# Sums of the second feed-forward weights: made on GpSimd between its weight loads instead of on VectorE

## Chip, cores and metric

One Trainium2 chip, all eight cores, each with one sequence of the batch and the whole set of weights. The metric is the device time in microseconds of the slowest core, as the median of several executions.

## What is computed

A two-layer trunk over x of 8 x 4096 x 1024. What matters here is the feed-forward part of each layer:

```python
for l in range(DEPTH):
    h = rms_norm(x, norm1_g[l])
    ...
    x = x + jnp.einsum('bsc,cd->bsd', mix, w_out[l])
    h = rms_norm(x, norm2_g[l])
    f = jnp.square(jax.nn.relu(jnp.einsum('bsd,df->bsf', h, w_ff1[l])))
    x = x + jnp.einsum('bsf,fd->bsd', f, w_ff2[l])
return rms_norm(x, final_g)
```

D_MODEL is 1024 and the hidden width is 4096. The mixer between the two norms (gating, convolution, output projection) is not touched.

## The kernel before

Each core works through 4096 positions in four blocks of 1024, and through both layers for each block: eight stages, i = 0 to 7, layer i % 2 (LI is 2). In a stage come the input projection, the convolution and gating, the output projection, and then the feed-forward part in four quarters q = 0 to 3 of the hidden width, each with a first product (W1) and a second product (W2). Activations lie in SBUF as channels by positions; both weight matrices are in bf16.

Many of these products are made in the manner of Strassen and Winograd: a 2 x 2 product of blocks with seven block products in place of eight. It needs sums of quadrants of the weights: s1 = a21 + a22, s2 = s1 - a11, s3 = a11 - a21, s4 = a12 - s2, each 128x2048 in SBUF. s1 and s2 fill a weight slot named ("s1", q) for W1 and ("s2", q) for W2; s3 is written over a21; s4 goes into the slot ("t", q), half 0 for W1 and half 1 for W2. W1 is multiplied so in the quarters 1 to 3 of each stage (`seven_main`, products p1 to p7, `multiply` at line 584). W2 is multiplied so in the quarters 0 to 2 of the stages i >= 2 (`second_main`, products x1 at line 657, x2 at 668, x5 at 678, x6 at 687, the others at 584).

The sums of W1 are made in the stages 0 and 1 and those of W2 in the stages 2 and 3 (`sums_made`), once per layer. SyncE stores each of them to HBM (`keep_made`), and later stages load them.

Each engine runs its own program in a fixed order that is written out, with semaphore waits between them:

- TensorE's order of the products of a quarter q is `seven_main(q)` and then, for W2, x1 and x2, then x6(0), x7(0), x5(0), x6(1) and so on. `sums_in` waits for the sum that a product needs. In front of x6 of a quarter 1 or 2 stand the last products of W1 and the first of W2.
- VectorE (`vector_program`) makes in `seven_sums`, for each of the four j of a quarter: c11 (an addition from PSUM, line 1487, and a square at line 1490 with both operands in SBUF), three sums of F for W2's products (`f_sum`, line 1481, both operands in SBUF), c21 (line 1496), c12 (line 1503), the fourth sum of F, c22 (line 1509). Those of c11's first half, c21, c12 and c22 read PSUM and SBUF. Behind c22 of j = 1, 2, 3 and behind the loop stands `weight_sum(i, 2, q, k)` (line 1423). In quarter 0 the four calls stand among `ff1_mul` and `tile_sum` in the loop over hc. The additions to X are at line 1543. Before the feed-forward part VectorE adds the output projection to X (line 1394), adds squares (`sq_add`, line 1244) and applies the norm (`norm_h`, line 1234).
- ScalarE copies and squares between the products.
- GpSimd (`pool_program`) issues the weight loads in the order of `fills_of(i)`: per quarter 1 or 2 in the stages 2 and 3 it is w1 half 0, s1, w1 half 1, t, w2 half 1, w2 half 0, and no load for s2, since that is made. There are eight slots of 1 MB, taken in turn. A load waits in `slot_free` until the products that read the slot's last content are done, and its store to HBM too. Line 1847 issues the loads of kept weights, line 1839 those of s4. Waits stand in GpSimd's own queue, so what is behind a waiting load waits too. In its start-up it makes a few masks (lines 1783 to 1808, and 1800 for the gating weights).
- SyncE loads x, moves the convolution's data through HBM and stores the kept weights.

Of the kernel before, what the change touches and what calls it, by code (L numbers as in the profile page):

```python
# [11 lines left out]
ALU = mybir.AluOpType  # L12
# [32 lines left out]
def second_in_seven(i, q):  # L45
    return i >= LI and q <= 2


def sums_made(i, which):
    return i < LI if which == 1 else LI <= i < 2 * LI  # L50
# [44 lines left out]
def slot_of(i, *fill):  # L95
    return PLACE[(i, fill)] % SLOTS
# [82 lines left out]
def slot_free(on, i, *fill):  # L179
    prior = fill_before(i, *fill)  # L180
    if prior is not None:
        on.wait_ge(*done_with(*prior))
        if stored(*prior):
            on.wait_ge("ws%d" % slot_of(i, *fill), *prior)


def build_once(known):
# [116 lines left out]
    def half(slot, k):  # L304
        return W[:, slot, 4 * k:4 * k + 4, :].rearrange("p a b -> p (a b)")
# [67 lines left out]
    def tensor_program():  # L373
# [188 lines left out]

        def sums_in(i, which, q, k):
            if sums_made(i, which):
                on.wait_ge("sums", i, which, q, k)
            elif k == 4:
                on.wait_ge("%s%d" % ("wz"[which - 1], slot_of(i, "t", q)), i, which, q)
            elif k == 3:
                weights_in(i, "w%d" % which, q, 1)
            else:  # L570
                weights_in(i, "s%d" % which, q)
# [647 lines left out]
    def vector_program():  # L1219
# [181 lines left out]
            dve.tensor_tensor(out=Fb[:, tt, hc, :], in0=bank(ff1_bank[(i, 0, tt, hc)]),  # L1401
                              in1=relu_slots[HC_ORDER.index(hc) % 4], op=ALU.mult).then_inc(*C.tick("f", i, 0, tt, hc))

        def weight_sum(i, which, q, k):
            s0, s1 = slot_of(i, "w%d" % which, q, 0), slot_of(i, "w%d" % which, q, 1)
            ss, st = slot_of(i, "s%d" % which, q), slot_of(i, "t", q)
            on.wait_ge("w%d" % s1, i, ("w%d" % which, q, 1))
            a11, a12, a21, a22 = half(s0, 0), half(s0, 1), half(s1, 0), half(s1, 1)
            if k == 1:
                slot_free(on, i, "s%d" % which, q)  # L1410
                out, in0, in1, op = half(ss, 0), a21, a22, ALU.add
            elif k == 2:
                on.wait_ge("w%d" % s0, i, ("w%d" % which, q, 0))
                on.wait_ge("sums", i, which, q, 1)
                out, in0, in1, op = half(ss, 1), half(ss, 0), a11, ALU.subtract
            elif k == 3:
                on.wait_ge("sums", i, which, q, 1)
                out, in0, in1, op = a21, a11, a21, ALU.subtract
            else:
                slot_free(on, i, "t", q)  # L1420
                on.wait_ge("sums", i, which, q, 2)
                out, in0, in1, op = half(st, which - 1), a12, half(ss, 1), ALU.subtract
            dve.tensor_tensor(out=out, in0=in0, in1=in1, op=op).then_inc(*C.tick("sums", i, which, q, k))

        def tile_sum(i, k):
            def quarter(k, tt):
# [82 lines left out]
            dve.tensor_tensor(out=v, in0=bank(seven_bank[("a", i, q, j)]), in1=v, op=ALU.add).then_inc(*C.tick("sum", "c22", i, q, j))  # L1509

        def seven_sums(i, q):
            second, made = second_in_seven(i, q), second_in_seven(i, q) and sums_made(i, 2)
            for j in range(4):
                c11(i, q, j)
                if j and second:
                    f_sum(i, q, 3, j - 1)
                    f_sum(i, q, 2, j - 1)
                    f_sum(i, q, 1, j - 1)
                if j:
                    c21(i, q, j - 1)  # L1520
                c12(i, q, j)
                if j and second:
                    f_sum(i, q, 4, j - 1)
                c22(i, q, j)
                if made and j >= 1:
                    weight_sum(i, 2, q, j)
            if made:
                weight_sum(i, 2, q, 4)
            if not second:
                c21(i, q, 3)  # L1530

# [94 lines left out]
        for i in range(NL):  # L1626
# [93 lines left out]
            for hc in range(4):  # L1720
                ff1_mul(i, 1, hc)
                if hc < 3:
                    tile_sum(i, (3, 2, 4)[hc])
                if second_in_seven(i, 0):
                    if hc:
                        for k in (3, 2, 1, 4):
                            f_sum(i, 0, k, hc - 1)
                    if sums_made(i, 2):
                        weight_sum(i, 2, 0, hc + 1)
            if second_in_seven(i, 0):  # L1730
                for k in (3, 2, 1, 4):
                    f_sum(i, 0, k, 3)
            for q in range(3):
                if second_in_seven(i, q):
                    second_sums(i, q)
                else:
                    for k in range(16):
                        ff2_add(i, q, k // 8, k % 8)
                        if q == 0 and k == 1:
                            tile_sum(i, 1)  # L1740
                        if sums_made(i, 1) and k >= 9 and k % 2:
                            weight_sum(i, 1, q + 1, (k - 7) // 2)
                seven_sums(i, q + 1)
            for dco in range(8):
                if more and dco < 4:
# [27 lines left out]
    def pool_program():  # L1773
# [18 lines left out]
        def consts():  # L1792
# [3 lines left out]
            for j in range(PH):  # L1796
# [6 lines left out]
                                     channel_multiplier=-PH)  # L1803
                w.then_inc(*(C.tick("wmq", j) if j < PH - 1 else C.tick("wm")))

        gp.memset(SEL[:], 0.0).then_inc(*C.tick("sz"))
        on.wait_ge("sz")
        gp.affine_select(out=SEL[:].rearrange("p (c j) -> p c j", j=PH), in_=SEL[:].rearrange("p (c j) -> p c j", j=PH),
# [2 lines left out]
        for i in range(NL):  # L1811
            l = i % LI
            for fill in fills_of(i):
                if fill[0] == "tap":
                    continue
                s = slot_of(i, *fill)
                if i == 0 and fill == ("wi", 2):
                    masks()
                    on.wait_ge("x06", 0)
                    for kc in range(8):  # L1820
                        gp.dma_start(out=W[:, s:s + 2, kc, :],
                                     in_=w_in[kc * 128:(kc + 1) * 128, 1024:2048].rearrange("p (a c) -> p a c", a=2)).then_inc(*C.dma("wk%d" % kc, 0))
                    on.wait_ge("x17", 0)
                if i == 0 and fill[0] == "wi" and fill[1] >= 2:
                    continue
                if fill[0] in ("s1", "s2") and sums_made(i, int(fill[0][1])):
                    continue
                if fill[0] == "t" and i < LI:
                    continue
                slot_free(on, i, *fill)  # L1830
                if fill == ("wo", 0):
                    on.wait_ge("spread3", i)
                elif fill == ("w1", 0, 1):
                    on.wait_ge("gather3", i)
                if fill[0] == "t":
                    q = fill[1]
                    if q:
                        on.wait_ge("ws%d" % slot_of(l, *fill), l, fill)
                        gp.dma_start(out=half(s, 0), in_=std[l, q, 0]).then_inc(*C.dma("w%d" % s, i, 1, q))
                    if second_in_seven(i, q) and not sums_made(i, 2):  # L1840
                        on.wait_ge("ws%d" % slot_of(LI + l, *fill), LI + l, fill)
                        gp.dma_start(out=half(s, 1), in_=std[l, q, 1]).then_inc(*C.dma("z%d" % s, i, 2, q))
                    continue
                if i >= LI:
                    made = LI + l if stored(LI + l, fill) and i >= 2 * LI else l
                    on.wait_ge("ws%d" % slot_of(made, *fill), made, fill)
                    gp.dma_start(out=tapflat(s), in_=wbd[l, KEPT_NO[fill]]).then_inc(*C.dma("w%d" % s, i, fill))  # L1847
                    continue
                src = src_of[fill[0]](l, fill).rearrange("(kc p) c -> p kc c", p=128)
                gp.dma_start(out=W[:, s, :, :], in_=src).then_inc(*C.dma("w%d" % s, i, fill))  # L1850
                if i == 0 and fill == ("wi", 0):
                    consts()


    def sync_program():
# [51 lines left out]
        def keep_made(i, which, q, name):  # L1907
            l, s = i % LI, slot_of(i, *name)
            if name[0] == "t":
                on.wait_ge("sums", i, which, q, 4)  # L1910
                sp.dma_start(out=std[l, q, which - 1], in_=half(s, which - 1)).then_inc(*C.dma("ws%d" % s, i, name))
            elif name[0] == "s1" or name[0] == "s2":
                on.wait_ge("sums", i, which, q, 2)
                sp.dma_start(out=wbd[l, KEPT_NO[name]], in_=tapflat(s)).then_inc(*C.dma("ws%d" % s, i, name))
            elif which == 1:
                on.wait_ge("sums", i, which, q, 3)
                sp.dma_start(out=wbd[l, KEPT_NO[name]], in_=tapflat(s)).then_inc(*C.dma("ws%d" % s, i, name))
            else:
                on.wait_ge("sums", i, which, q, 3)
                sp.dma_start(out=wbd[l, KEPT_NO[name]][:, 0:2048], in_=half(s, 0)).then_inc(*C.dma("ws%d" % s, i, name))  # L1920

        def out_store(i, tt, hf):
# [156 lines left out]
```

## Time and profile before

| | |
|---|---|
| median of 3 runs | 2694.93 us (2689.31 to 2822.95) |
| the profiled execution | 2695.15 us, span of its slowest core 2693.7 us |
| spans of the eight cores | 2675.7 to 2693.7 us |
| mean granted clock of TensorE | 0.983 to 0.989 of full |
| TensorE, VectorE, ScalarE, GpSimd busy | 2552.0, 1771.8, 1151.8, 150.3 us |

The profile is of core 2, the slowest. A row of a group of instructions gives line, engine, operation, output and inputs, count, busy time and mean duration. Idle time stands in brackets with what ended it. An engine's busy time does not tell how much of it lies on the path that sets the end.

### The profile page before, as it was taken

To read this page: it belongs to the slowest core of one execution; us is meant where nothing else is said; L and a number is where in the kernel's file an instruction comes from. 1 tells how busy PE (TensorE), PEld (TensorE's weight loads), DVE (VectorE), ACT (ScalarE), POOL (GpSimd) and SP (SyncE) were. 2 spreads that over 40 slices of the span, in tenths; PEclk is the share of its full clock that TensorE was granted. 3 is DMA by queue.
4 is the path that set the end of the run, shared out by engine and by line. 5 is a ranking of instruction groups with operands and counts; after the bars stand their busy time and mean duration, and the time that the engine had idled before them with its cause. 6 is when DMAs were issued, how large, how long until landed. Compare 5 with 4: busy or idle time off the path is not lost.

```text
span 2693.7 us, 39782 instructions; the slowest of 8 cores (2675.7 to 2693.7 us)
## 1 busy us (share of the span) xinstructions
PE 2552.0 (95%) x12389; PEld 1202.1 (45%) x12389; DVE 1771.8 (66%) x2856; ACT 1151.8 (43%) x1937; POOL 150.3 (6%) x256
## 2 busy tenths in 40 slices
PE   5899998999899999999999999999999999999997
PEld 1544445444354344544445444454444544454443
DVE  3655567555557886578766776567765677656775
ACT  2542345424445225542445434363443633445324
POOL 2000000000000000000000000000000000000000
PEclk8999999999999999999999999999999999999998
DMA  7799947999463434343446334343444523323322
GB/s 150 202 207 193 188 94 207 209 214 209 170 219 112 155 118 157 106 168 118 173 155 213 133 141 164 104 155 122 168 157 156 209 97 149 141 97 131 141 107 90
DMA packets 156985, 417.43 MB, mean 155 GB/s; under 512 B 9712, under 2 KB 87664, under 8 KB 124656
## 3 DMA queue, kind: packets, MB, share of 16 engines
q0 software_dynamic: 73504, 231.75, 31.1%
q1 hardware_dynamic: 83280, 183.14, 20.7%
q8 instruction: 109, 1.79, 0.3%
q14 instruction: 92, 0.75, 0.1%
HBM read 350.89 MB, written 110.10 MB: 171 GB/s over the span
## 4 chain that ended last, share of the span: by engine, by line
PE 77%; DVE 10%; issue 5%; DMA 4%; ACT 3%; DVEq 0%; POOL 0%; SPq 0%; ACTq 0%; POOLq 0%
PE ps L584 27%; PE ps L741 11%; PE ps L548 7%; PE ps L530 7%; PE ps L490 4%; PE ps L431 4%; PE ps L426 3%; PE ps L459 3%; PE ps L678 2%; DVE H L1234 2%; PE ps L687 2%; PE ps L415 2%; PE ps L668 2%; PE ps L469 2%; DVE X L1543 1%
## 5 line engine op out<-in xcount | busy, mean ns | idle before, releaser
L1543 DVE TENSOR_TENSOR X<-ps,X 128x512 f32<-128x512 f32 x504 | 340.7, 689 | 109.7 <-PE ps L584 67.3
L741 PE MATMUL ps<-F,W 128*128 128x512 bf16 x1792 | 397.8, 382 | 13.8 <-DVE X L1613 13.8
L584 PE MATMUL ps<-H,W 128*128 128x512 bf16 x1536 | 368.7, 379 | 0.0
L1063 ACT ACTIVATE SQ<-ps 128x512 f32<-128x512 f32 x96 | 57.3, 597 | 606.9 <-PE ps L584 606.9
L741 PEld LDWEIGHTS ps<-F,W 128*128 128x128 bf16 x1792 | 176.2, 98 | 229.2 <-issue 21.3
L530 PE MATMUL ps<-MIX,W 128*128 128x512 bf16 x1024 | 229.8, 382 | 14.3 <-DMA MIX<-gad 12.2
L1613 DVE TENSOR_TENSOR X<-ps,X 128x512 f32<-128x512 f32 x224 | 152.4, 688 | 136.6 <-PE ps L741 136.3
L584 PEld LDWEIGHTS ps<-H,W 128*128 128x128 bf16 x1536 | 150.2, 98 | 181.4 <-issue 0.9
L548 PE MATMUL ps<-H,W 128*128 128x512 bf16 x1024 | 225.6, 379 | 2.5 <-DVE H L1234 2.5
L584 PE MATMUL ps<-VN,W 128*128 128x512 bf16 x768 | 197.1, 379 | 0.0
L1847 POOL DMA_DIRECT2D W<-wbd x162 | 85.1, 529 | 1825.6 <-PE ps L584 784.5
L1234 DVE SCALAR_TENSOR_TENSOR H<-X,PV,NSD 128x512 bf16<-128x512 f32 x208 | 146.0, 746 | 46.0 <-ACT NSD L952 46.0
L584 PE MATMUL ps<-GP,W 128*128 128x512 bf16 x672 | 172.4, 379 | 0.5
L530 PEld LDWEIGHTS ps<-MIX,W 128*128 128x128 bf16 x1024 | 100.4, 98 | 136.8 <-issue 21.8
L548 PEld LDWEIGHTS ps<-H,W 128*128 128x128 bf16 x1024 | 99.6, 98 | 125.9 <-issue 9.6
L426 PE MATMUL ps<-H,W 128*128 128x512 bf16 x488 | 126.4, 395 | 16.3 <-DVE H L1234 13.8
L490 PE MATMUL ps<-GP,W 128*128 128x256 bf16 x1024 | 129.5, 275 | 5.1 <-DMA GP<-spd 3.4
L941 ACT ACTIVATE VN<-X 128x512 bf16<-128x512 f32 (+1 forms) x120 | 72.5, 628 | 141.0 <-DVE X L1394 76.5
L1394 DVE TENSOR_TENSOR X<-ps,X 128x512 f32<-128x512 f32 x128 | 83.0, 685 | 64.9 <-PE ps L530 64.6
L1260 DVE TENSOR_TENSOR MIX<-SIG,ps 128x512 bf16<-128x512 f32 x64 | 43.8, 686 | 120.5 <-ACT SIG L973 120.5
L431 PE MATMUL ps<-H,W 128*128 128x512 bf16 x488 | 118.7, 387 | 0.0
L459 PE MATMUL ps<-W,H 128*128 128x512 bf16 x512 | 117.9, 379 | 0.0
(148 smaller groups left out, 3615.3 us busy)
## 6 DMA issues: line engine op xcount, KB each, us to landing
W<-wbd POOLq DMA_DIRECT2D x162, 1024.0 KB, 7.1
wbd<-W SPq DMA_DIRECT2D x56, 1024.0 KB, 11.8
W<-w_ff POOLq DMA_DIRECT2D x32, 1024.0 KB, 27.2
W<-tapd SPq DMA_DIRECT2D x24, 1024.0 KB, 5.2
X<-xT SPq DMA_DIRECT2D x64, 256.0 KB, 12.3
outT<-X SPq DMA_DIRECT2D x16, 1024.0 KB, 4.2
W<-std POOLq DMA_DIRECT2D x30, 512.0 KB, 5.7
MIX<-xT SPq DMA_DIRECT2D x48, 256.0 KB, 7.2
```

The costliest lines, as they stand in the source:

```text
L426: pe.matmul(bank(bv), lhsT=W[:, sv, dc, gi * 128:(gi + 1) * 128], rhs=H[:, dc, tsl(tt)], start=(dc == 0), stop=(dc == 7))
L431: mm = pe.matmul(bank(bg), lhsT=W[:, sg, dc, gi * 128:(gi + 1) * 128], rhs=H[:, dc, tsl(tt)], start=(dc == 0), stop=(dc == 7))
L459: mm = pe.matmul(bank(b), lhsT=H[:, dc, tc * 128:(tc + 1) * 128], rhs=W[:, s, dc, :], start=(dc == 0), stop=(dc == 7))
L490: mm = pe.matmul(o, lhsT=lhs, rhs=GP[:, gi, a, HALO - q:HALO - q + NM], start=(q == 0), stop=(q == NQ - 1))
L530: mm = pe.matmul(bank(b), lhsT=W[:, s, kc, (dco % 4) * 128:(dco % 4 + 1) * 128], rhs=mixv(kc, tt), start=(kc == 0), stop=(kc == 7))
L548: mm = pe.matmul(bank(b), lhsT=W[:, s, dc, (hc % 4) * 128:(hc % 4 + 1) * 128], rhs=H[:, dc, tsl(tt)], start=(dc == 0), stop=(dc == 7))
L584: mm = pe.matmul(bank(b), lhsT=lhs[kc], rhs=rhs[kc], start=start and kc == 0, stop=kc == 3, skip_group_check=True)
L741: mm = pe.matmul(bank(b), lhsT=W[:, s, hc, (dco % 4) * 128:(dco % 4 + 1) * 128], rhs=Fb[:, tt, hc, :], start=first and hc == hcs[0], stop= ...
L1234: dve.scalar_tensor_tensor(out=ho, in0=xa, scalar=pvc(O_G1 if n == "n1" else O_G2, l * 8 + dc), in1=ns, op0=ALU.mult, op1=ALU.mult).then_i ...
L1543: dve.tensor_tensor(out=xs(dco, tt), in0=bank(b), in1=xs(dco, tt), op=ALU.add).then_inc(*done)
L1613: dve.tensor_tensor(out=xs(dco, tt), in0=bank(ff2_bank.get((i, q, tt, dco), 0)), in1=xs(dco, tt), op=ALU.add).then_inc(*C.tick("xf", i, q, ...
L1847: gp.dma_start(out=tapflat(s), in_=wbd[l, KEPT_NO[fill]]).then_inc(*C.dma("w%d" % s, i, fill))
```

## The change

The four sums of W2's quadrants of each made quarter leave VectorE's program: the calls in `seven_sums` and in quarter 0 go, and `weight_sum` keeps only W1. GpSimd gets them as `second_weight_sums`. In quarter 0 they stand where the fill ("s2", 0) is passed over, behind the loads of both halves of W2. For quarter q = 1 and 2 they stand behind the issue of the load of w1 half 0 of quarter q + 1, which comes right after the two loads of quarter q's W2. The one semaphore for all sums becomes two, sums1 (counted by VectorE) and sums2 (counted by GpSimd); TensorE and SyncE wait on the one that belongs.

```diff
         def sums_in(i, which, q, k):
             if sums_made(i, which):
-                on.wait_ge("sums", i, which, q, k)
+                on.wait_ge("sums%d" % which, i, q, k)
...
-        def weight_sum(i, which, q, k):
+        def weight_sum(i, q, k):
...
         def seven_sums(i, q):
-            second, made = second_in_seven(i, q), second_in_seven(i, q) and sums_made(i, 2)
+            second = second_in_seven(i, q)
...
                 c22(i, q, j)
-                if made and j >= 1:
-                    weight_sum(i, 2, q, j)
-            if made:
-                weight_sum(i, 2, q, 4)
...
                         for k in (3, 2, 1, 4):
                             f_sum(i, 0, k, hc - 1)
-                    if sums_made(i, 2):
-                        weight_sum(i, 2, 0, hc + 1)
...
+        def second_weight_sums(i, q):
+            s0, s1 = slot_of(i, "w2", q, 0), slot_of(i, "w2", q, 1)
+            ss, st = slot_of(i, "s2", q), slot_of(i, "t", q)
+            a11, a12, a21, a22 = half(s0, 0), half(s0, 1), half(s1, 0), half(s1, 1)
+            slot_free(on, i, "s2", q)
+            on.wait_ge("w%d" % s1, i, ("w2", q, 1))
+            gp.tensor_tensor(out=half(ss, 0), in0=a21, in1=a22, op=ALU.add).then_inc(*C.tick("sums2", i, q, 1))
+            on.wait_ge("w%d" % s0, i, ("w2", q, 0))
+            on.wait_ge("sums2", i, q, 1)
+            gp.tensor_tensor(out=half(ss, 1), in0=half(ss, 0), in1=a11, op=ALU.subtract).then_inc(*C.tick("sums2", i, q, 2))
+            gp.tensor_tensor(out=a21, in0=a11, in1=a21, op=ALU.subtract).then_inc(*C.tick("sums2", i, q, 3))
+            on.wait_ge("sums2", i, q, 2)
+            gp.tensor_tensor(out=half(st, 1), in0=a12, in1=half(ss, 1), op=ALU.subtract).then_inc(*C.tick("sums2", i, q, 4))
...
+                if fill == ("s2", 0) and sums_made(i, 2):
+                    second_weight_sums(i, 0)
+                    continue
...
                     gp.dma_start(out=tapflat(s), in_=wbd[l, KEPT_NO[fill]]).then_inc(*C.dma("w%d" % s, i, fill))
+                    if fill[0] == "w1" and fill[1] >= 2 and fill[2] == 0 and sums_made(i, 2):
+                        second_weight_sums(i, fill[1] - 1)
                     continue
```

## Rows read from the trace of the kernel before

**Rows 1.** The page: busy time of the engines; the chain that ended last.

```profile
PE 2552.0 (95%) x12389; PEld 1202.1 (45%) x12389; DVE 1771.8 (66%) x2856; ACT 1151.8 (43%) x1937; POOL 150.3 (6%) x256
...
PE 77%; DVE 10%; issue 5%; DMA 4%; ACT 3%; DVEq 0%; POOL 0%; SPq 0%; ACTq 0%; POOLq 0%
```

**Rows 2.** One line's instructions: VectorE's weight sums (ns: least, median, most).

```profile
L1423 DVE TENSOR_TENSOR W<-W x48: 1215/1216/1219, 215.2 to 1307.4; 128x2048 bf16<-128x2048 bf16 x48
```

**Rows 3.** Timeline of TensorE: ends of the compared stretches of i = 2 to 5.

```profile
846.53 2.12 PE L548 MATMUL ps<-H,W 128*128 128x512 bf16 x9 [0.29 <-DVE H L1234]
...
1062.74 0.38 PE L426 MATMUL ps<-H,W 128*128 128x512 bf16 x1 [0.88 <-DVE H L1234]
...
1172.45 2.13 PE L548 MATMUL ps<-H,W 128*128 128x512 bf16 x9 [0.29 <-DVE H L1234]
...
1396.53 0.38 PE L415 MATMUL ps<-VN,ONESB 128*128 128x512 bf16 x1 [1.65 <-ACT VN L941]
...
1503.27 2.12 PE L548 MATMUL ps<-H,W 128*128 128x512 bf16 x9 [0.29 <-DVE H L1234]
...
1710.37 0.38 PE L426 MATMUL ps<-H,W 128*128 128x512 bf16 x1 [0.89 <-DVE H L1234]
...
1820.03 2.13 PE L548 MATMUL ps<-H,W 128*128 128x512 bf16 x9 [0.29 <-DVE H L1234]
...
2037.52 0.38 PE L415 MATMUL ps<-VN,ONESB 128*128 128x512 bf16 x1 [1.65 <-ACT VN L941]
```

**Rows 4.** The same timeline: stops at x2, three of i = 2, one of i = 4.

```profile
881.64 1.87 PE L668 MATMUL ps<-F,W 128*128 128x512 bf16 x4 [3.64 <-DVE X L1543]
...
935.50 0.64 PE L668 MATMUL ps<-F,W 128*128 128x512 bf16 x2 [2.06 <-DVE F L1496]
...
987.75 0.59 PE L668 MATMUL ps<-F,W 128*128 128x512 bf16 x2 [2.06 <-DVE F L1496]
...
1587.65 1.89 PE L668 MATMUL ps<-F,W 128*128 128x512 bf16 x8 [0.65 <-DVE X L1543]
```

**Rows 5.** Groups of instructions of GpSimd: its two widest selects.

```profile
L1800 POOL TENSOR_SCALAR_AFFINE_SELECT WM<-F 32x1024 bf16<-32x1024 f32 x4 | 5.1, 1275 | 0.8 <-DMA F<-pt 0.4
...
L1808 POOL TENSOR_SCALAR_AFFINE_SELECT SEL<-SEL 128x128 bf16<-128x128 bf16 x1 | 0.5, 512 | 0.2 <-POOL SEL L1806 0.2
```

**Rows 6.** Timeline of GpSimd in stage i = 2: its load issues.

```profile
823.15 1.59 POOL L1847 DMA_DIRECT2D W<-wbd  x3 [24.48 <-DMA MIX<-gad]
...
907.12 1.57 POOL L1847 DMA_DIRECT2D W<-wbd  x3 [32.37 <-PE ps L584]
924.04 0.53 POOL L1847 DMA_DIRECT2D W<-wbd  x1 [15.35 <-PE ps L584]
```

**Rows 7.** The loads into W issued from 905 to 935 us.

```profile
DMA to landing us min/median/max: 5.1/7.1/9.7
```

**Rows 8.** Timeline of TensorE: the first x6 of quarter 1, i = 2.

```profile
935.93 1.91 PE L687 MATMUL ps<-U,W 128*128 128x512 bf16 x4
```

**Rows 9.** Timeline of VectorE in quarter 1 of i = 2, within `seven_sums`.

```profile
912.40 0.69 DVE L1490 SCALAR_TENSOR_TENSOR F<-SQ 128x512 bf16<-128x512 f32 x1
913.01 0.42 DVE L1481 TENSOR_TENSOR U<-F 128x512 bf16<-128x512 bf16 x1
...
914.21 0.68 DVE L1496 TENSOR_TENSOR F<-ps,NSD 128x512 bf16<-128x512 f32 x1
915.05 0.69 DVE L1503 TENSOR_TENSOR SIG<-ps,SIG 128x512 f32<-128x512 f32 x1 [0.16 <-PE ps L584]
```

**Rows 10.** Timeline of VectorE ahead of the feed-forward part of i = 2.

```profile
836.80 0.68 DVE L1244 TENSOR_TENSOR U<-U,SQ 128x512 f32<-128x512 f32 x1
837.40 1.41 DVE L1234 SCALAR_TENSOR_TENSOR H<-X,PV,NSD 128x512 bf16<-128x512 f32 x2
```

**Rows 11.** Timeline of TensorE: sixteen matmuls behind a long and a short stop.

```profile
712.28 6.15 PE L741 MATMUL ps<-F,W 128*128 128x512 bf16 x16 [8.26 <-DVE X L1613]
...
1374.43 3.61 PE L741 MATMUL ps<-F,W 128*128 128x512 bf16 x16 [2.37 <-DVE X L1613]
```

More of the change, by code:

```diff
@@ L1402, in ff1_mul @@
                               in1=relu_slots[HC_ORDER.index(hc) % 4], op=ALU.mult).then_inc(*C.tick("f", i, 0, tt, hc))
-        def weight_sum(i, which, q, k):
-            s0, s1 = slot_of(i, "w%d" % which, q, 0), slot_of(i, "w%d" % which, q, 1)
-            ss, st = slot_of(i, "s%d" % which, q), slot_of(i, "t", q)
-            on.wait_ge("w%d" % s1, i, ("w%d" % which, q, 1))
+        def weight_sum(i, q, k):
+            s0, s1 = slot_of(i, "w1", q, 0), slot_of(i, "w1", q, 1)
+            ss, st = slot_of(i, "s1", q), slot_of(i, "t", q)
+            on.wait_ge("w%d" % s1, i, ("w1", q, 1))
             a11, a12, a21, a22 = half(s0, 0), half(s0, 1), half(s1, 0), half(s1, 1)
             if k == 1:
-                slot_free(on, i, "s%d" % which, q)
+                slot_free(on, i, "s1", q)
                 out, in0, in1, op = half(ss, 0), a21, a22, ALU.add
             elif k == 2:
-                on.wait_ge("w%d" % s0, i, ("w%d" % which, q, 0))
-                on.wait_ge("sums", i, which, q, 1)
+                on.wait_ge("w%d" % s0, i, ("w1", q, 0))
+                on.wait_ge("sums1", i, q, 1)
                 out, in0, in1, op = half(ss, 1), half(ss, 0), a11, ALU.subtract
             elif k == 3:
-                on.wait_ge("sums", i, which, q, 1)
+                on.wait_ge("sums1", i, q, 1)
                 out, in0, in1, op = a21, a11, a21, ALU.subtract
@@ L1420, in weight_sum @@
                 slot_free(on, i, "t", q)
-                on.wait_ge("sums", i, which, q, 2)
-                out, in0, in1, op = half(st, which - 1), a12, half(ss, 1), ALU.subtract
-            dve.tensor_tensor(out=out, in0=in0, in1=in1, op=op).then_inc(*C.tick("sums", i, which, q, k))
+                on.wait_ge("sums1", i, q, 2)
+                out, in0, in1, op = half(st, 0), a12, half(ss, 1), ALU.subtract
+            dve.tensor_tensor(out=out, in0=in0, in1=in1, op=op).then_inc(*C.tick("sums1", i, q, k))
         def tile_sum(i, k):
@@ L1741, in vector_program @@
                         if sums_made(i, 1) and k >= 9 and k % 2:
-                            weight_sum(i, 1, q + 1, (k - 7) // 2)
+                            weight_sum(i, q + 1, (k - 7) // 2)
                 seven_sums(i, q + 1)
@@ L1909, in keep_made @@
             if name[0] == "t":
-                on.wait_ge("sums", i, which, q, 4)
+                on.wait_ge("sums%d" % which, i, q, 4)
                 sp.dma_start(out=std[l, q, which - 1], in_=half(s, which - 1)).then_inc(*C.dma("ws%d" % s, i, name))
             elif name[0] == "s1" or name[0] == "s2":
-                on.wait_ge("sums", i, which, q, 2)
+                on.wait_ge("sums%d" % which, i, q, 2)
                 sp.dma_start(out=wbd[l, KEPT_NO[name]], in_=tapflat(s)).then_inc(*C.dma("ws%d" % s, i, name))
             elif which == 1:
-                on.wait_ge("sums", i, which, q, 3)
+                on.wait_ge("sums%d" % which, i, q, 3)
                 sp.dma_start(out=wbd[l, KEPT_NO[name]], in_=tapflat(s)).then_inc(*C.dma("ws%d" % s, i, name))
             else:
-                on.wait_ge("sums", i, which, q, 3)
+                on.wait_ge("sums%d" % which, i, q, 3)
                 sp.dma_start(out=wbd[l, KEPT_NO[name]][:, 0:2048], in_=half(s, 0)).then_inc(*C.dma("ws%d" % s, i, name))
```

## Prediction

> **What bounds the kernel now.** I read the page's first and fourth parts first. TensorE is busy 95% of the span and carries 77% of the chain that ended last; VectorE is busy 66% and carries 10%; GpSimd is busy 6%, nearly all of it in issuing loads [rows 1]. So TensorE is the bound, and VectorE matters only in the places where TensorE stops for it. The reader is to look for those places next to the moved work, and then for what shares a resource with it on its new engine.
>
> **What is removed.** VectorE's line for weight sums has 48 instructions of 1216 ns [rows 2]: 24 for the first weights (stages i = 0 and 1), which stay, and 24 for the second (i = 2 and 3, quarters 0, 1, 2, four each), which go. 24 x 1.216 = 29.2 us of busy time. What that is worth on the path is read by setting the stages that make these sums against the stages of the same layer that load them ready-made; all else in them is the same. From the first stop for H in the feed-forward part to the first wait of the next stage, i = 2 takes 1062.74 - 846.53 = 216.2 us, and i = 4 takes 1710.37 - 1503.27 = 207.1. For the other layer, i = 3 takes 1396.53 - 1172.45 = 224.1 and i = 5 takes 2037.52 - 1820.03 = 217.5 [rows 3]. The difference, 9.1 + 6.6 = 15.7 us, is what VectorE's 24 instructions cost the end. It is visible where TensorE begins the second product of a quarter (line 668): it stops 3.64 and 2.06, 2.06 us for VectorE in i = 2, and 0.65 us at the same place of i = 4 [rows 4]; behind each stop the first matmuls also run slower. So the part removed gives at most 15.7 us, 0.6% of the time. Nothing in this change can therefore bring 2%, which is about what a measurement of this kernel can tell from no change.
>
> **What is added.** GpSimd gets 24 instructions over 128x2048 bf16 with two operands in SBUF. The trace has none such. Its nearest rows are selects with one operand: 32x1024 in 1275 ns, 128x128 in 512 ns [rows 5]. Per column and operand that is 1.245 ns by the long one alone, or (1275 - 512) / 896 = 0.85 ns by the slope. If the second operand is free, 2048 columns take 2 x 1.275 = 2.55 us, the low end; if each operand is read in turn, 2 x 2048 x 0.85 = 3.5 us to 2 x 2048 x 1.245 = 5.1 us, the high end. I take 4.3, the middle of the last two, since both operands have to be read. Four make 17.2 us a block, in six blocks.
>
> **Where they run.** In the quarters 1 and 2 GpSimd issues three loads at 907.12 (the two halves of the second weights and the next quarter's first), and now the sums behind them [rows 6]. The first load lands 5.1 us later at the earliest, 7.1 in the middle [rows 7], so a block starts at about 912.3 and is done at 929.5. TensorE first needs a sum at 935.93 [rows 8], where VectorE had delayed it; the second sum, the one it wants, is there by 921. Queued behind the block on GpSimd are the load of 924.04 [rows 6] and the two after it; they move by some 7 us and are wanted only when the next quarter's first products start, over 20 us later. SyncE's three stores of the sums wait for them too and slide by a few us, with nothing urgent behind them. So the wait for the results costs 0, and even at 5.1 us an instruction the fourth sum would be there at 932.7. In quarter 0 the sums follow the three loads of 823.15 [rows 6]: landing of the second at 829, four sums until 848 or so, needed after 880. That is 0 as well, and the two loads behind it are for quarter 1.
>
> **What it does to VectorE.** The two engines now both read SBUF operands at once. VectorE's instructions here are of two kinds: those with one operand in PSUM, and those with both in SBUF (the square at line 1490, the four sums of F at line 1481, the norm at line 1234, the addition at line 1244) [rows 9, 10]. Per round of 6 us a quarter has five of the second kind and four of the first. No row shows a GpSimd instruction that reads SBUF beside one of the second kind, so the price is bounded from both sides. Low end: they do not touch each other, 0 (below nothing it cannot go, as a second reader makes no instruction shorter). High end: one excludes the other for a whole instruction. I take the high end, as the nearest case in structure is two engines asking for one reader, and I find nothing in the rows that would let the slow one yield midway. This is the step on which all hangs.
>
> The Trainium skill, page "SBUF — State Buffer", section "Who interferes with whom", says that a VectorE instruction with two SBUF inputs contends with a GpSimd instruction that reads SBUF, and that the lock is held for the full instruction. No row of this trace shows it. By that rule the sum is the forecast's; without it, it would be the first rival's. The page "GPSIMD Engine Reference", section 3.1, has 4497 ns for a two-input add of 2048 fp32 columns, and by it a block would last 18.0 us in place of 17.2, an estimate.
>
> Laid out for quarter 1 of i = 2, with 4.3 us a sum: the square at 912.40 waits until 916.6 (4.2 lost), then each of the next three sums of F gets through between two GpSimd sums, and waits about 4.3 for the next one. VectorE has done at 931.4 what it had done at 914.3: 17 us. It had only small idle gaps to absorb that (0.16 to 1.0 us at a time), and TensorE waits for it after at most 1 us, as the banks and c22's sum go round every product. Less the stops that VectorE's own sums had caused (15.7 / 6 = 2.6), plus the clock: after a stop of 8.26 us sixteen matmuls took 6.15 us, after 2.37 they took 3.61 [rows 11], so 2.5 more. That is 17 - 1 - 2.6 + 2.5 = 16 us a block. If VectorE instead keeps the reader through a run of such instructions and GpSimd gets it only in VectorE's other work, it loses 4.2 + 3 x 2.9 = 12.9, absorbs 2 in its gaps, has smaller clock losses of 2 in sum: 12.9 - 2 - 2.6 + 2 = 10. Four blocks: 40 to 64. Quarter 0 falls on the norm at 836.80 to 847 [rows 10], where VectorE is without a gap and TensorE's next matmuls wait for it: 0.9 + 4.3 + 4.3 = 9.5 lost, less 1 of slack, plus 2 of clock, less the 2.6 to 4.4 that it had cost: 6 to 8 a block, 12 to 15 for two. Sum: +52 to +79, middle +65.
>
> The profiled execution takes 2695.15 us for a span of 2693.7, and the median of the runs is 2694.93, so both bases agree. Forecast: 2695 + 65 = **2760 us**.
>
> **The rivals.** (1) No exclusion: GpSimd's sums run beside all of VectorE's work. For it speaks that VectorE's instructions all keep the same time beside GpSimd's load issues, as 1215 to 1219 ns for 48 sums [rows 2]; against it, that those issues read no operands. Then the 15.7 us come back and nothing is added: 2695 - 16 = 2679 us. It is the side of faster; it decides when a square at line 1490 keeps 0.69 us within a GpSimd sum. (2) They share the reader piecewise: VectorE's instructions with two SBUF operands run at half speed within the 17.2 us of a block. These take some 40% of VectorE's time (five of nine, 0.35 to 0.6 us each), so about 5 us are lost a block against 4.9 removed: 2695 to 2715, say 2705 us. (3) The results come late: GpSimd needs over 7.8 us a sum, the fourth is not there when the quarter's last kind of product wants it, and TensorE waits. From the rows of its selects that is far off; at 9 us, without any exclusion, it would cost 4 x (9 - 7.8) = 5 us in each of four blocks, less the 16: 2699 us.
>
> **How the numbers follow.** Forecast's case 0.60. With sums of 2.55 us, 1.75 us less each, 16 of them in quarters 1 and 2 and 6 that hit the norm in quarter 0, its +52 would be +14, or 2709; with 5.1 us its +79 would be +97, or 2792. No exclusion 0.23, piecewise 0.14, late results 0.03. The range goes from the first rival, with its few us of spread, to the forecast's upper end: 2676 to 2790. The likeliest case alone has 2709 to 2790. Over 2% slower is above 2749, some three quarters of the forecast's case, 0.46; within 2% is the rest of it with all rivals, 0.53; faster by over 2% has no mechanism, 0.01.
>
> **What would show it.** Right: GpSimd shows 24 new instructions of 3.5 to 5.1 us, and VectorE's square and F sums among them last 3 to 5 us in place of 0.4 to 0.7, or show idle time of that length in front; TensorE gets stops of several us inside the seven products of quarters 1 and 2 of i = 2 and 3 alone, and a low granted clock behind them; stages i = 4 to 7 keep their lengths. Wrong: if VectorE's instructions keep their durations, line 668's stops shrink to 0.4 to 0.7 us and i = 2 takes as long as i = 4, rival 1 holds; if they double, rival 2. If TensorE waits at the second product for GpSimd's sums, it is rival 3.

## The result and the profile after

The changed kernel takes 1.0237 times as long as the one before, 95% interval 1.0196 to 1.0277: on 2694.93 us that is +64 us (53 to 75), against the +65 of the forecast. Of both kernels some executions were disturbed, which lifts the medians over all runs (2755.88 us after, 2758.3 before), so only the ratio, made without those, is used. The profiled execution took 2762.11 us, its slowest core 2761.0.

The page of the kernel after, its first part and its chain, beside [rows 1]:

```profile
PE 2547.4 (92%) x12163; PEld 1202.2 (44%) x12389; DVE 1823.2 (66%) x2832; ACT 1153.4 (42%) x1937; POOL 251.4 (9%) x280
...
PE 77%; DVE 10%; issue 5%; DMA 4%; ACT 3%; DVEq 0%; POOL 0%; SPq 0%; ACTq 0%; POOLq 0%
```

VectorE lost 24 instructions of 1.216 us, 29.2 us in all, and yet its busy time rose by 51.4 us. So instructions that stayed became longer, by some 80 us in sum. The chain's shares don't tell of it at all: they are the same to the percent. GpSimd gained 101 us for its 24 sums. They stand in four groups:

```profile
L1810 POOL TENSOR_TENSOR W<-W 128x2048 bf16<-128x2048 bf16 x6 | 25.9, 4316 | 0.0
L1812 POOL TENSOR_TENSOR W<-W 128x2048 bf16<-128x2048 bf16 x6 | 25.9, 4312 | 0.0
L1809 POOL TENSOR_TENSOR W<-W 128x2048 bf16<-128x2048 bf16 x6 | 25.4, 4228 | 0.9
L1806 POOL TENSOR_TENSOR W<-W 128x2048 bf16<-128x2048 bf16 x6 | 24.3, 4057 | 26.6 <-DMA W<-wbd 26.6
```

They take 4.06 to 4.32 us on average, where 4.3 had been taken. Now quarter 1 of i = 2, where [rows 9] were read. First GpSimd's timeline, then VectorE's, then TensorE's:

```profile
918.63 4.06 POOL L1806 TENSOR_TENSOR W<-W 128x2048 bf16<-128x2048 bf16 x1 [3.55 <-DMA W<-wbd]
922.83 4.31 POOL L1809 TENSOR_TENSOR W<-W 128x2048 bf16<-128x2048 bf16 x1
927.11 4.23 POOL L1810 TENSOR_TENSOR W<-W 128x2048 bf16<-128x2048 bf16 x1
931.29 4.22 POOL L1812 TENSOR_TENSOR W<-W 128x2048 bf16<-128x2048 bf16 x1
```

```profile
919.07 4.16 DVE L1490 SCALAR_TENSOR_TENSOR F<-SQ 128x512 bf16<-128x512 f32 x1
923.16 4.27 DVE L1481 TENSOR_TENSOR U<-F 128x512 bf16<-128x512 bf16 x1
927.53 4.08 DVE L1481 TENSOR_TENSOR U<-U,F 128x512 bf16<-128x512 bf16 x1
931.53 4.26 DVE L1481 TENSOR_TENSOR F<-F 128x512 bf16<-128x512 bf16 x1
935.72 0.68 DVE L1496 TENSOR_TENSOR F<-ps,NSD 128x512 bf16<-128x512 f32 x1
936.32 0.67 DVE L1503 TENSOR_TENSOR SIG<-ps,SIG 128x512 f32<-128x512 f32 x1
936.92 0.41 DVE L1481 TENSOR_TENSOR GP<-F,U 128x512 bf16<-128x512 bf16 x1
```

```profile
938.08 1.86 PE L584 MATMUL ps<-GP,W 128*128 128x512 bf16 x4 [13.08 <-DVE RT L1509]
939.74 1.91 PE L584 MATMUL ps<-VN,W 128*128 128x512 bf16 x4
```

The reader is to lay the first two over each other. Four of VectorE's instructions, those with both operands in SBUF, take 4.1 to 4.3 us in place of 0.69 and 0.42, and each ends 0.3 to 0.5 us behind the end of a GpSimd sum (922.7, 927.1, 931.3, 935.5). The fourth sum of F, at 936.92 with GpSimd done, takes 0.41 again. TensorE meanwhile ran out of work and stopped for 13.08 us; the same stop stands in the three other blocks (13.15, 13.23 and 13.09 us). Behind it four matmuls take 1.86 us where 1.03 is usual. The granted clock of these stretches:

```profile
918.00:935.00 17.00, 6.95 (x32) 2.96 (x31) 16.55 (x6) 3.67 (x7) 16.22 (x4) 0.81 0.51 213
935.00:938.00 3.00, 0.00 (x0) 0.00 (x0) 3.00 (x6) 0.82 (x2) 0.52 (x1) 0.50 0.43 175
938.00:950.00 12.00, 11.87 (x46) 5.02 (x48) 8.83 (x17) 7.83 (x15) 1.10 (x2) 0.83 0.23 82
```

The columns are the stretch and its length, the busy time (and instructions) of TensorE, its weight loads, VectorE, ScalarE and GpSimd, and then the clock, the DMA share and GB/s. The clock is at 0.50, the lower of its two levels (1.2 GHz), at the end of the stop, and 0.83 on average over the 12 us behind it.

In quarter 0 the norm is hit, as [rows 10] had let expect:

```profile
834.53 3.65 DVE L1244 TENSOR_TENSOR U<-U,SQ 128x512 f32<-128x512 f32 x1
838.10 8.99 DVE L1234 SCALAR_TENSOR_TENSOR H<-X,PV,NSD 128x512 bf16<-128x512 f32 x2
```

```profile
847.23 0.58 PE L548 MATMUL ps<-H,W 128*128 128x512 bf16 x1 [4.86 <-DVE H L1234]
```

And the second product's start in a later quarter, beside [rows 4], has the short stop of the stages without sums:

```profile
957.25 1.89 PE L668 MATMUL ps<-F,W 128*128 128x512 bf16 x8 [0.65 <-DVE X L1539]
```

To set runs against each other I use two stretches. S2 is stage i = 2, from the output projection's first stop in one stage to that of the next; S3 is i = 3, from there to the first stop at the next square sums (line 415). Both are read off TensorE's timeline. First the kernel before (the end of its S3 is the 1396.53 of [rows 3]), then the kernel after:

```profile
814.10 2.10 PE L530 MATMUL ps<-MIX,W 128*128 128x512 bf16 x9 [0.26 <-DVE MIX L1385]
...
1140.09 2.10 PE L530 MATMUL ps<-MIX,W 128*128 128x512 bf16 x9 [0.26 <-DVE MIX L1385]
```

```profile
811.83 2.10 PE L530 MATMUL ps<-MIX,W 128*128 128x512 bf16 x9 [0.25 <-DVE MIX L1385]
...
1172.58 2.10 PE L530 MATMUL ps<-MIX,W 128*128 128x512 bf16 x9 [0.26 <-DVE MIX L1385]
...
1440.42 5.28 PE L741 MATMUL ps<-F,W 128*128 128x512 bf16 x16 [2.03 <-DVE X L1609]
...
1464.19 0.38 PE L415 MATMUL ps<-VN,ONESB 128*128 128x512 bf16 x1 [1.64 <-ACT VN L941]
```

Before they last 326.0 and 256.4 us. After they last 360.8 and 291.6 us, +34.8 and +35.2, together 70 us. The spans differ by 67.3. The rest is 2.3 us less ahead of S2, 4.3 more between the end of S3 and stage i = 4 (2.5 of it a wait for the convolution's data; whether the change has a part in it is not shown) and 4.7 less behind. S3 has a scatter of its own: the sixteen matmuls at line 741 near its end take 3.61 us in some runs and 5.3 in others, as here ([rows 11] has 3.61). So less than 2 us in S3 says little.

A mark inside the stages tells what quarter 0 has of the loss: the stop at line 584 behind the first x6 of quarter 0, before GpSimd begins on quarter 1. First before, then after:

```profile
887.70 1.02 PE L584 MATMUL ps<-U,W 128*128 128x512 bf16 x4 [0.95 <-DVE X L1543]
...
1211.99 1.02 PE L584 MATMUL ps<-U,W 128*128 128x512 bf16 x4 [1.17 <-DVE X L1543]
```

```profile
894.37 1.02 PE L584 MATMUL ps<-U,W 128*128 128x512 bf16 x4 [1.16 <-DVE X L1539]
...
1252.62 1.02 PE L584 MATMUL ps<-U,W 128*128 128x512 bf16 x4 [1.17 <-DVE X L1539]
```

From the start of its stretch the mark comes after 73.6 and 71.9 us before, and after 82.5 and 80.0 after: +8.9 and +8.1. The other 53 us of the 70 belong to the four blocks of quarters 1 and 2, 13 each.

### The profile page after: what moved, and what is told of

Same layout as the page of the kernel before. It is cut to its first block, busy times and chain, and to the rows that moved or that the text cites. A ratio compares the mean times of both kernels' runs of the same rounds, so it can differ in the third digit from the quotient of the medians.

```text
span 2761.0 us, 39558 instructions; the slowest of 8 cores (2740.0 to 2761.0 us)
## 1 busy us (share of the span) xinstructions
PE 2547.4 (92%) x12163; PEld 1202.2 (44%) x12389; DVE 1823.2 (66%) x2832; ACT 1153.4 (42%) x1937; POOL 251.4 (9%) x280
## 4 chain that ended last, share of the span: by engine, by line
PE 77%; DVE 10%; issue 5%; DMA 4%; ACT 3%; DVEq 0%; POOL 0%; SPq 0%; ACTq 0%; POOLq 0%
PE ps L584 27%; PE ps L741 11%; PE ps L548 8%; PE ps L530 7%; PE ps L490 4%; PE ps L431 3%; PE ps L459 3%; PE ps L426 3%; DVE H L1234 2%; PE ps L678 2%; PE ps L415 2%; PE ps L687 2%; PE ps L668 2%; PE ps L469 1%; PE ps L657 1%
## 5 line engine op out<-in xcount | busy, mean ns | idle before, releaser
L584 PE MATMUL ps<-H,W 128*128 128x512 bf16 x1498 | 365.5, 381 | 2.0
L548 PE MATMUL ps<-H,W 128*128 128x512 bf16 x1000 | 230.4, 386 | 19.2 <-DVE H L1234 17.5
L1234 DVE SCALAR_TENSOR_TENSOR H<-X,PV,NSD 128x512 bf16<-128x512 f32 x208 | 161.1, 818 | 49.4 <-ACT NSD L952 49.4
L426 PE MATMUL ps<-H,W 128*128 128x512 bf16 x484 | 121.7, 385 | 16.6 <-DVE H L1234 13.8
L584 PEld LDWEIGHTS ps<-GP,W 128*128 128x128 bf16 x672 | 65.4, 98 | 136.0 <-issue 59.9
L584 PEld LDWEIGHTS ps<-VN,W 128*128 128x128 bf16 x768 | 75.0, 99 | 95.8 <-issue 9.7
## 6 DMA issues: line engine op xcount, KB each, us to landing
X<-xT SPq DMA_DIRECT2D x64, 256.0 KB, 13.1
```

The source lines that it names most:

```text
L426: pe.matmul(bank(bv), lhsT=W[:, sv, dc, gi * 128:(gi + 1) * 128], rhs=H[:, dc, tsl(tt)], start=(dc == 0), stop=(dc == 7))
L548: mm = pe.matmul(bank(b), lhsT=W[:, s, dc, (hc % 4) * 128:(hc % 4 + 1) * 128], rhs=H[:, dc, tsl(tt)], start=(dc == 0), stop=(dc == 7))
L584: mm = pe.matmul(bank(b), lhsT=lhs[kc], rhs=rhs[kc], start=start and kc == 0, stop=kc == 3, skip_group_check=True)
L1234: dve.scalar_tensor_tensor(out=ho, in0=xa, scalar=pvc(O_G1 if n == "n1" else O_G2, l * 8 + dc), in1=ns, op0=ALU.mult, op1=ALU.mult).then_i ...
```

## The experiments

The theory: a reading GpSimd instruction holds every VectorE instruction with two SBUF operands until it ends, one gets through in between, and TensorE waits for VectorE. The rivals: the waits and late loads that the new order puts on GpSimd; GpSimd's activity or writes as such; a sharing by bytes. Each experiment changes the kernel after, except where it says otherwise.

**The sums left out.** All but 16 of the 2048 columns of the second weights' sums are left out; order, waits and stores stay.

```diff
-            a11, a12, a21, a22 = half(s0, 0), half(s0, 1), half(s1, 0), half(s1, 1)
+            a11, a12, a21, a22 = (half(s, k)[:, 0:16] for s in (s0, s1) for k in (0, 1))
...
```

> GpSimd's 24 instructions are cut from 2048 to 16 columns, so most of the second weights' sums is left out; waits, stores and loads stay. Both theories (VectorE is held by a reading GpSimd instruction; or the loss comes from waits and late loads that the move brought) see VectorE's sums gone. Holding theory: nothing is held any more, and stages i = 2 and 3 take as long as 4 and 5, which is 15.7 us under the kernel before: ratio 0.994. Waits theory: the order and the waits on GpSimd are still there, so a good part of the 66 us stays: ratio above 1.005.

Ratio 0.9933 (0.9914 to 0.9953); S2 is 317.0 and S3 248.1 us, 9.0 and 8.3 under before. The order and the waits on GpSimd cost nothing, and 17.3 us is what VectorE's own sums had cost (15.7 was read from [rows 3]).

**The sums in pieces.** The same work, cut into 512 columns.

```diff
+            def pieces(k, out, in0, in1, op):
+                for n in range(4):
+                    c = slice(n * 512, (n + 1) * 512)
+                    o = gp.tensor_tensor(out=out[:, c], in0=in0[:, c], in1=in1[:, c], op=op)
+                o.then_inc(*C.tick("sums2", i, q, k))
...
```

> Each of GpSimd's sums is cut into four instructions of 512 columns, the same bytes and the same total time (about 1.1 us each, 17 us a block). Theory that VectorE is held for one whole GpSimd instruction and then gets through once: in the 17 us of a block sixteen of VectorE's instructions with two SBUF operands get through in place of four, each waiting about 0.5 to 1 us, so the stop of 13.1 us in each of four blocks shrinks to 4 to 7 us in sum and the time falls to 2700 to 2725 us (ratio 1.002 to 1.011). Theory that the two share a reader by bytes, or that only the total work of GpSimd counts: stops and time stay as with whole sums, ratio 1.02.

Ratio 1.0115 (1.0097 to 1.0132), S2 339.7 and S3 271.1 us: half of the loss is gone by the ratio, and more by the stretches (28 us are left of 70), with the work unchanged. VectorE's timeline in quarter 1 of i = 2:

```profile
918.97 1.28 DVE L1490 SCALAR_TENSOR_TENSOR F<-SQ 128x512 bf16<-128x512 f32 x1
920.17 1.37 DVE L1481 TENSOR_TENSOR U<-F 128x512 bf16<-128x512 bf16 x1
921.64 1.19 DVE L1481 TENSOR_TENSOR U<-U,F 128x512 bf16<-128x512 bf16 x1
922.75 1.37 DVE L1481 TENSOR_TENSOR F<-F 128x512 bf16<-128x512 bf16 x1
924.05 0.68 DVE L1496 TENSOR_TENSOR F<-ps,NSD 128x512 bf16<-128x512 f32 x1
924.65 0.67 DVE L1503 TENSOR_TENSOR SIG<-ps,SIG 128x512 f32<-128x512 f32 x1
925.25 1.28 DVE L1481 TENSOR_TENSOR GP<-F,U 128x512 bf16<-128x512 bf16 x1
```

The unit of the hold is the GpSimd instruction: with pieces, VectorE's instructions last 1.2 to 1.4 us, and those that read PSUM keep 0.68. Each stop of 13.1 us became two, of 2.4 to 2.5 and 1.1 to 2.6 us. The expectation ended at 1.011, so it is just passed. GpSimd's pieces take 1.36 us on average and not 1.1, which fits their being held in turn; I had no term for that.

**Writes alone.** Each sum becomes three fills of its output; nothing is read, the sums are left out.

```diff
+                for n in range(3):
+                    ...
+                    o = gp.memset(out, 0.0)
...
```

> Each of GpSimd's sums is replaced by three fills with zero of the same 128x2048 output, which write SBUF and read nothing, so the sums of the second weights are left out. If what holds VectorE is the reading of operands, its instructions keep 0.69 and 0.42 us among the fills, and the time is 2675 to 2685 us. If any busy GpSimd instruction, or its writes, holds VectorE, they last as long as one fill (about 1.5 us) and TensorE stops for some us in each of the six blocks: 2700 us or more.

2676.67 us in one execution, S2 317.0. GpSimd is busy for 22.6 us a block, more than with the sums, and VectorE does not notice. GpSimd's timeline, and VectorE's squares of the whole run (ns: least, median, most):

```profile
910.45 22.59 POOL L1808 MEMSET W<- 128x2048 bf16 x12 [3.69 <-DMA W<-wbd]
```

```profile
L1490 DVE SCALAR_TENSOR_TENSOR F<-SQ x96: 691/692/694, 229.9 to 2623.1; 128x512 bf16<-128x512 f32 x96
```

So it is neither GpSimd's activity nor its writes. The next load behind the block goes out at 932.99 us, behind 16 columns at 922.11, and S2 is no longer for it: late loads are not the cause either.

**One operand read.** Each sum becomes a copy of one operand; the sums are left out.

```diff
-            gp.tensor_tensor(out=half(ss, 0), in0=a21, in1=a22, op=ALU.add).then_inc(*C.tick("sums2", i, q, 1))
+            gp.tensor_copy(out=half(ss, 0), in_=a22).then_inc(*C.tick("sums2", i, q, 1))
...
```

> Each of GpSimd's sums becomes a copy of one operand into the same output (the sums are left out), so GpSimd reads one SBUF operand in place of two. Holding theory: VectorE's instructions with two SBUF operands still last to the end of the GpSimd instruction beside them, only that this is shorter, 1.8 to 2.6 us, so stops of 4 to 8 us in each of four blocks and 2690 to 2715 us. If it takes two reads of GpSimd to hold VectorE: durations as in the kernel before, and 2675 to 2685 us.

2700.02 us in one execution, S2 327.2 and S3 263.4 (317.0 and 248.1 with the sums left out). Copies take 1.9 to 2.4 us, and VectorE's sums of F last up to 2.1:

```profile
L1481 DVE TENSOR_TENSOR F<-F x72: 411/420/2112, 869.3 to 2604.9; 128x512 bf16<-128x512 bf16 x72
```

One read of GpSimd's is enough to hold, for as long as it lasts. The stops were smaller than expected (1.2 to 3.6 us); that a hold of 2 us falls in part into VectorE's idle gaps would explain it, but is not shown.

**The same reading elsewhere.** As with the sums left out, and GpSimd adds a constant to itself into scratch while VectorE works on the second product.

```diff
+                    if q >= 2 and sums_made(i, 2):
+                        for n in range(16):
+                            ...
+                            gp.tensor_tensor(out=SCR[:], in0=wm, in1=wm, op=ALU.add).then_inc(...)
...
```

> As e3_tiny (the second weights' sums left out but for 16 columns), and GpSimd gets 16 additions of 512 columns with two SBUF operands (a constant mask into scratch) behind each of its loads of s4 for quarters 2 and 3 in i = 2 and 3, so in the second product of the quarters 1 and 2, where VectorE adds from PSUM to X with one SBUF operand. Holding theory, with two SBUF operands of VectorE as its condition: the additions to X keep 0.69 us, TensorE has no new stop, and the time is that of e3_tiny, 2673 to 2680 us. If any reading GpSimd instruction slows VectorE: additions to X of 1 us and more beside it, and 2690 us or more.

2677.42 us in one execution. GpSimd's first sixteen start at 925.05 and end at 943.8. A line was added to this kernel, so line 1481 is 1482 and 1539 is 1540. VectorE beside the first of them, and then all its additions to X of the run (ns: least, median, most):

```profile
924.75 1.64 DVE L1482 TENSOR_TENSOR F<-F 128x512 bf16<-128x512 bf16 x1
926.31 0.68 DVE L1497 TENSOR_TENSOR F<-ps,NSD 128x512 bf16<-128x512 f32 x1
926.91 0.68 DVE L1540 TENSOR_TENSOR X<-ps,X 128x512 f32<-128x512 f32 x1
927.51 1.24 DVE L1482 TENSOR_TENSOR GP<-F,U 128x512 bf16<-128x512 bf16 x1
928.67 1.87 DVE L1540 TENSOR_TENSOR X<-ps,X 128x512 f32<-128x512 f32 x3
```

```profile
L1540 DVE TENSOR_TENSOR X<-ps,X x504: 674/692/693, 874.0 to 2605.7; 128x512 f32<-128x512 f32 x168
```

Both kinds stand in one stretch: the two sums of F that are left there last 1.64 and 1.24 us, the additions from PSUM keep 0.68, and none of the run takes over 693 ns. S2 is 320.9 us against 317.0, and S3 252.7 against 248.1, so the expectation of no new stop was missed. In each of the four blocks TensorE stops at line 669 for 1.0 and 0.9 us in place of 0.65 once, which is the two held sums; I had overlooked that they fall in the stretch. Of what is left of the difference, 0.9 us is a wait for a DMA in S2's output projection, and 1.7 the scatter at line 741. The 17 us of GpSimd's reading in each block cost nothing else that the trace shows.

**Quarter 0 alone on GpSimd.** Quarters 1 and 2 are VectorE's as before.

```diff
-                    if fill[0] == "w1" and fill[1] >= 2 and fill[2] == 0 and sums_made(i, 2):
-                        second_weight_sums(i, fill[1] - 1)
...
```

> Only quarter 0's sums are on GpSimd; those of quarters 1 and 2 are back on VectorE. If the parts add, as the holding theory has it, the two blocks of quarter 0 cost what they cost in the changed kernel (stops of 4.9 + 3 x 1.3 us and 2.8 + 1.5 + 2 x 1.3 us at the norm, less the stops of 3.64 and 3.28 us that go at the second product) and the rest is as before: +3 to +12 us, ratio 1.001 to 1.005. If the loss came from the whole order on GpSimd, it would be a third of 66 us, ratio 1.008.

Two executions, 2712.91 and 2717.33 us beside a median of 2694.78 before, are too few for an interval. S2 is 333.6 and S3 269.1 us, +7.6 and +12.7: 20.3 us for two blocks, more than the 3 to 12 expected. At the mark in quarter 0 it is +9.1 and +10.9, against +8.9 and +8.1 in the kernel after; most of what S3 has beyond that is the scatter at line 741. The norm's stops in i = 2 (1.22, 4.08 and 3 x 1.28 us) are in sum near those of the kernel after (9.1 against 8.7 us), but behind them matmuls run slow (granted clock 0.60 from 851 to 865 us), which I had left out. By this run the other four blocks have 70 - 20 = 50 us of the loss, 12.5 each; by the mark 13.

**VectorE's sums in other places (from the kernel before).** First:

```diff
-                if made and j >= 1:
+                if made and 1 <= j <= 2:
                     weight_sum(i, 2, q, j)
-            if made:
-                weight_sum(i, 2, q, 4)
...
                 u(i, q, 1)
+                if sums_made(i, 2):
+                    weight_sum(i, 2, q, 3)
...
                 u(i, q, 3)
+                if sums_made(i, 2):
+                    weight_sum(i, 2, q, 4)
...
+            if sums_made(i, 2):
+                weight_sum(i, 2, 0, 1)
+                weight_sum(i, 2, 0, 2)
             for dco in range(8):
                 wout_add(i, 1, dco)
+                if sums_made(i, 2) and dco == 0:
+                    weight_sum(i, 2, 0, 3)
...
```

> All sums stay on VectorE, as in the kernel before, but four places change: in quarter 0 the first three come right behind the last addition of the output projection's first half and the first of its second half, where VectorE idles up to 2.76 us, and the fourth into the loop over hc at hc = 1; in quarters 1 and 2 the third comes in front of v2(0) and the fourth in front of v3(0), where VectorE has 0.5 and 1 us idle. If the 15.7 us that the sums cost lie in VectorE's lateness at the start of the second product, most of it comes back: 2680 to 2688 us, ratio 0.994 to 0.9975. If the sums' place does not matter, since VectorE's work is the same: ratio 1.000.

Ratio 0.9994 (0.9976 to 1.0013), S2 322.6 and S3 258.2: missed. Quarters 1 and 2 gained as meant (0.6 us at line 668 in place of 2.06 and more), but quarter 0's sums waited for their loads, with the norm behind them:

```profile
830.52 1.23 DVE L1423 TENSOR_TENSOR W<-W 128x2048 bf16<-128x2048 bf16 x1 [1.12 <-DMA W<-wbd]
833.05 1.23 DVE L1423 TENSOR_TENSOR W<-W 128x2048 bf16<-128x2048 bf16 x1 [1.31 <-DMA W<-wbd]
...
839.00 0.69 DVE L1244 TENSOR_TENSOR U<-U,SQ 128x512 f32<-128x512 f32 x1 [1.80 <-ACT SQ L941]
```

Then with quarter 0's sums among the first product's additions, and quarters 1 and 2 as in the last run:

```diff
                 ff1_mul(i, 0, hc)
+                if sums_made(i, 2) and hc == 0:
+                    weight_sum(i, 2, 0, 1)
...
                         norm_h(i, "n2", 1, k - 1, xs)
+                if sums_made(i, 2) and hc >= 2:
+                    weight_sum(i, 2, 0, hc)
...
```

> All sums on VectorE again, quarters 1 and 2 as in e6_spread, but quarter 0's first three go into VectorE's idle time of 1.4 to 1.9 us between the norm instructions of the first product's first half (after the addition of hc = 0, 2 and 3) and not ahead of the norm, where in e6_spread they waited for their loads and made the norm late. If the place is what counts, i = 2 takes 317 to 320 us from one first matmul of the output projection to the next, where the kernel before takes 326.0, e6_spread 322.6 and the one with the sums left out 317.0; the time is 2679 to 2685 us, ratio 0.994 to 0.9965. If VectorE's work there is on the path anyway, it stays at 0.998 or above.

Ratio 0.9956 (0.9939 to 0.9973), median 2680.8 us, S2 320.0 and S3 253.1: 12 us under the kernel before, and the fastest of all that compute everything. Of the 17.3 us that the sums cost in S2 and S3, 9.3 came back; by the ratios it is 12 of 18. So half to two thirds came back without another engine.

## Why the prediction came out as it did

- *What is removed* (15.7 us): 17.3 measured by the sums left out.
- *What is added* (4.3 us a sum, none of it waited for): 4.06 to 4.32 us on average. That waits, loads and stores cost nothing held: order and waits alone are free in the run with 16 columns, and so are loads that go out late in the run with fills.
- *VectorE held for whole instructions*: right, with its condition. The kernel after shows the hold, the fills show that it takes reading, the copies that one read is enough, the pieces that its unit is the instruction, and the additions elsewhere that instructions reading one SBUF operand go free. The Trainium skill, page "SBUF — State Buffer", section "Who interferes with whom", states this rule; the trace agrees (4.16 us for a square of 0.69 beside a sum of 4.06).
- *The size of a hold*: laid out as 4.3 us lost each, 17 a block. Measured is (4.16 - 0.69) + (4.27 - 0.42) + (4.08 - 0.43) + (4.26 - 0.42) = 14.8 us, as the first came 0.4 us behind the start of a sum, and the own time of each is within the time held. TensorE's slack was put at 1 us and was 14.8 - 13.1 = 1.7. A block of quarter 1 or 2 came out at 12.5 to 13 us, between the 10 and the 16 of the two layouts; which instruction goes next was right in the first one: they alternate, and GpSimd did not give way.
- *Quarter 0*: put at 6 to 8 us a block, 12 to 15 for two, and measured at 8.9 and 8.1, so 17. This term was too small. The stops of i = 2 up to the mark grew by 5.7 us in sum and those of i = 3 by 4.0; the other 3 to 4 us are matmuls that ran slower (granted clock 0.50 from 847 to 860 us), for which 2 had been put.
- *The sum*: its middles were 52 us for the four blocks and 13 for the two, and the stretches have 53 and 17. That the forecast's +65 is so near the ratio's +64 is luck in part: the stretches have 70, the rest of the run gave some of it back, and the interval is 53 to 75.
- *The chances*: here the prediction failed. It forecast +65 us, but gave more chance to within 2% (0.53) than to slower by over 2% (0.46), and the ratio is 1.0237, though its interval reaches to 1.0196, just below the 2%. The step is the 0.60 for the hold, with a quarter of it below 2%. It left 0.40 to the cases without a whole hold, and with the sums, their pieces, the copies and the constant's additions GpSimd held such instructions each time; and it counted sums of 2.55 us as likely, though both operands must be read and the sums took 4.06 to 4.50. The rival of no hold was 2679 us; with nothing read, fills gave 2676.67, so its price was right and its premise wrong. The half-speed sharing and the late results were not seen.

## What to carry to other kernels

Before work goes from VectorE to GpSimd, count VectorE's instructions beside it that take both operands from SBUF: each can last as long as a whole reading GpSimd instruction. Here each 1.2 us taken off VectorE in quarters 1 and 2 cost it 3.7 (14.8 us for four). Put such work beside instructions that read PSUM, or cut it into short pieces. Where an engine is late at one point only, first look for its own idle time a few instructions on: that gave 12 us here, where the other engine took 64.

## What the hardware showed beyond that

A fill of 128x2048 bf16 takes GpSimd 1.80 us, a copy 1.9 to 2.4, the first sum of a block 4.06, the later ones of quarters 1 and 2 4.2 to 4.3; in quarter 0 two sums beside the norm took 4.5. So it looks as if the holding went both ways. In the same sense, pieces of 512 columns took 1.36 us on average in the seven products' part, and GpSimd's additions of 512 columns in the second product took 1.04. VectorE's busy time in the profile includes the time held, so a busier VectorE was a blocked one.
